# RMS norms: halves of x transposed as they become final, roots spread by a matmul, and the final norm fused with the one behind it

### What does this kernel compute?

```python
for l in range(DEPTH):                       # first block
    h = rmsnorm(x, norm_g[l])
    ...                                      # three mixers
    x = x + mixed @ w_out[l]
x = rmsnorm(x, final_norm_g)

for layer in range(DEPTH):                   # second block
    if layer == N_A_LAYERS:
        shared = shared_mla_kv(x, kv_norm_g, ...)
    x = x + 0.5 * swiglu(rms_norm(x, norm_g[layer, 0]), ffn_w13[layer, 0], ffn_w2[layer, 0])
    h = rms_norm(x, norm_g[layer, 1])
    ...                                      # convolution or attention, and memory attention
    x = x + concatenate([y_mix, y_mem]) @ w_out[layer]
    x = x + 0.5 * swiglu(rms_norm(x, norm_g[layer, 2]), ffn_w13[layer, 1], ffn_w2[layer, 1])

def rms_norm(x, g):
    return x * rsqrt(mean(x * x, axis=-1) + EPS) * g
```

### What does the change do?

Eight norms are built in another way. TensorE transposes the halves of x (128 tokens by 512 features) by plain transposes; for token tile 0 these stand ahead of the last product of w_out (or the last two products of w2), for tile 1 behind it. ScalarE squares each half on its own, and evicts the transposed blocks with the gain. The inverse roots (128x1) are spread to a 128x128 PSUM tile by one matmul for each token tile, and VectorE multiplies the evicted features by it. In three feed-forward stages the sums of the first weight chunks are taken ahead of the residual additions and in tiles of their own, and in all four the first chunk's products start half by half, with the fourth product drawn ahead of the third. The final norm of the first block is not finished before the next norm starts: x times the final gain is normed directly, with both sums of squares folded into one root, and x itself is scaled afterwards.

Lines that are taken out of the functions shown above are left out here, unless they stand beside their replacement.

```diff
+def norm_transposes_pe(e, g, key, x, ready, t):
     S = g.nm
+    for t, s in parts_of(ready, t):
+        e.wait_ge(*ready[t, s])
+        bank = g.banks.take(S, key, t, s)
+        for free in g.banks.free(key, t, s):
+            e.wait_ge(*free)
+        for k in range(4):
+            m = e.transpose(bank[:, k * P:(k + 1) * P], x[:, t, (4 * s + k) * P:(4 * s + k + 1) * P], g.const("eye"))
+        m.then_inc(*S.pe.up(key, "features", t, s))
+def norm_root_pe(e, g, key, t):
     S = g.nm
+    bank = g.banks.take(g.nr, key, "roots", t)
+    for free in g.banks.free(key, "roots", t):
+        e.wait_ge(*free)
+    e.wait_ge(*S.dve.at(key, "root", t))
+    e.matmul(bank[:, 0:P], g.nm_root[:, t:t + 1].to_broadcast([P, P]), g.const("eye"), start=True,
+             stop=True, skip_group_check=True).then_inc(*S.pe.up(key, "roots", t))
+def norm_pe(e, g, key, x, ready, root0):
+    yield
+    if root0:
+        norm_root_pe(e, g, key, 0)
+    norm_transposes_pe(e, g, key, x, ready, 1)
+    yield
+    norm_root_pe(e, g, key, 1)
...
+def norm_square_act(e, g, key, x, ready, t):
+    S = g.nm
+    for t, s in parts_of(ready, t):
+        e.wait_ge(*ready[t, s])
+        if t:
+            e.wait_ge(*S.act.at(key, "sum", 0, s))
+        e.activation(x_half(view(g.nm_sq, (1, D)), 0, s), x_half(x, t, s), ACT.Square, scale=D ** -0.5,
+                     accum_out=g.nm_ss[:, 2 * t + s:2 * t + s + 1]).then_inc(*S.act.up(key, "sum", t, s))
+def norm_gains_act(e, g, key, out, gain, t, s):
+    S = g.nm
+    e.wait_ge(*S.pe.at(key, "features", t, s))
+    bank = g.banks.get(key, t, s)
+    for k in range(4):
+        a = e.activation(out[:, 4 * s + k, t * P:(t + 1) * P], bank[:, k * P:(k + 1) * P], ACT.Copy,
+                         scale=g.col(gain, 4 * s + k))
+    a.then_inc(*S.act.up(key, gain, t, s))
...
+def norm_act(e, g, key, x, ready, out, gain, first=False, keep=False):
+    yield
+    norm_sqrt_table_act(e, g)
+    norm_square_act(e, g, key, x, ready, 0)
+    norm_root_act(e, g, key, ready, 0)
     if first:
         e.wait_ge(g.vectors_sem, 16)
+    yield
+    for t, s in parts_of(ready, 0):
+        norm_gains_act(e, g, key, out, gain, t, s)
+    yield
+    norm_square_act(e, g, key, x, ready, 1)
+    norm_root_act(e, g, key, ready, 1)
+    yield
+    for t, s in parts_of(ready, 1):
+        yield
+        norm_gains_act(e, g, key, out, gain, t, s)
+    if not keep:
+        norm_empty_act(g, key)
...
+def norm_eps_dve(e, g, key, ready, t):
+    S, s = g.nm, parts_of(ready, t)[0][1]
+    first = g.nm_ss[:, 2 * t + s:2 * t + s + 1]
+    e.wait_ge(*S.act.at(key, "sum", t, s))
+    e.tensor_scalar(first, first, EPS, None, ALU.add).then_inc(*S.dve.up(key, "eps", t))
+def norm_root_act(e, g, key, ready, t):
+    S, (first, last) = g.nm, (s for _, s in parts_of(ready, t))
+    e.wait_ge(*S.dve.at(key, "eps", t))
+    e.wait_ge(*S.act.at(key, "sum", t, last))
+    e.activation(g.nm_root[:, t:t + 1], g.nm_ss[:, 2 * t + last:2 * t + last + 1], ACT.Sqrt,
+                 bias=g.nm_ss[:, 2 * t + first:2 * t + first + 1]).then_inc(*S.act.up(key, "square root", t))
+def norm_root_dve(e, g, key, t):
+    S, root = g.nm, g.nm_root[:, t:t + 1]
+    e.wait_ge(*S.act.at(key, "square root", t))
+    e.reciprocal(root, root).then_inc(*S.dve.up(key, "root", t))
+def norm_scale_dve(e, g, key, out, gain, t, s):
     S = g.nm
+    z = out[:, 4 * s:4 * s + 4, t * P:(t + 1) * P]
+    roots = g.banks.get(key, "roots", t)[:, 0:P].unsqueeze(1).to_broadcast([P, 4, P])
+    e.wait_ge(*S.pe.at(key, "roots", t))
+    e.wait_ge(*S.act.at(key, gain, t, s))
+    e.tensor_tensor(z, z, roots, ALU.mult).then_inc(*S.dve.up(key, gain, t, s))
...
+def norm_dve(e, g, key, ready, out, gain, keep=False):
+    for t, s in parts_of(ready, 0):
+        yield
+        norm_scale_dve(e, g, key, out, gain, t, s)
+    yield
+    norm_eps_dve(e, g, key, ready, 1)
+    norm_root_dve(e, g, key, 1)
+    for t, s in parts_of(ready, 1):
+        yield
+        norm_scale_dve(e, g, key, out, gain, t, s)
+    if not keep:
+        norm_roots_empty_dve(g, key)
+    yield
...
@@ residual_pe, the last pair of k tiles
             t, s = i // 2, i % 2
+            if k0 + 2 >= k_tiles and i == 3:
+                norm_transposes_pe(e, g, key, x, ready, 0)
+                norm_root_pe(e, g, key, 0)
             for k in range(2):
                 m = e.matmul(banks[i], src[:, k0 + k, t * P:(t + 1) * P], w[:, k, s * 512:(s + 1) * 512],
                              start=k0 + k == 0, stop=k0 + k == k_tiles - 1, skip_group_check=True)
...
+def residual_norm_dve(e, g, wname, key, out, gain):
+    ready = residual_ready(g, wname)
+    residual_add_dve(e, g, wname, 0)
+    residual_add_dve(e, g, wname, 1)
+    norm_eps_dve(e, g, key, ready, 0)
+    norm_root_dve(e, g, key, 0)
+    residual_add_dve(e, g, wname, 2)
+    norm_scale_dve(e, g, key, out, gain, 0, 0)
+    residual_add_dve(e, g, wname, 3)
+    norm_eps_dve(e, g, key, ready, 1)
+    norm_scale_dve(e, g, key, out, gain, 0, 1)
+    norm_root_dve(e, g, key, 1)
+    norm_scale_dve(e, g, key, out, gain, 1, 0)
+    norm_scale_dve(e, g, key, out, gain, 1, 1)
+    norm_roots_empty_dve(g, key)
+def residual_final_norm_dve(e, g, wname, key, out, gain):
+    for i in range(2):
+        residual_add_dve(e, g, wname, i)
+        final_gain_dve(e, g, 0, i)
+    final_sums_dve(e, g, 0)
+    norm_root_dve(e, g, key, 0)
+    residual_add_dve(e, g, wname, 2)
+    final_gain_dve(e, g, 1, 0)
+    norm_scale_dve(e, g, key, out, gain, 0, 0)
+    residual_add_dve(e, g, wname, 3)
+    final_gain_dve(e, g, 1, 1)
+    final_sums_dve(e, g, 1)
+    norm_scale_dve(e, g, key, out, gain, 0, 1)
+    norm_root_dve(e, g, key, 1)
+    norm_scale_dve(e, g, key, out, gain, 1, 0)
+    norm_scale_dve(e, g, key, out, gain, 1, 1)
+    norm_roots_empty_dve(g, key)
...
+def final_square_act(e, g, t, s):
+    e.wait_ge(*residual_ready(g, f"w_out{DEPTH - 1}")[t, s])
+    e.activation(x_half(g.fn_sq, t, s), x_half(g.x3, t, s), ACT.Square, scale=D ** -0.5,
+                 accum_out=g.fn_ss[:, 2 * t + s:2 * t + s + 1]).then_inc(*g.fn.act.up("sum", t, s))
+def final_norm_act(e, g, key, ready, out, gain):
+    norm_sqrt_table_act(e, g)
+    for t in range(TT):
+        for s in range(2):
+            final_square_act(e, g, t, s)
+        norm_square_act(e, g, key, g.x_gained, ready, t)
+        norm_root_act(e, g, key, ready, t)
         if t:
+            final_root_act(e, g)
+        for s in range(2):
+            norm_gains_act(e, g, key, out, gain, t, s)
+    norm_empty_act(g, key)
+def final_gain_dve(e, g, t, s):
     e.wait_ge(g.final_sem, 16)
+    e.wait_ge(*residual_ready(g, f"w_out{DEPTH - 1}")[t, s])
+    e.tensor_tensor(x_half(g.x_gained, t, s), x_half(g.x3, t, s), g.final_gain[:, s * HALF:(s + 1) * HALF], ALU.mult
+                    ).then_inc(*g.fn.dve.up("gained", t, s))
+def final_sums_dve(e, g, t):
+    F, S = g.fn, g.nm
+    squares, first = g.fn_root[:, t:t + 1], g.nm_ss[:, 2 * t:2 * t + 1]
+    e.wait_ge(*F.act.at("sum", t, 0))
+    e.wait_ge(*F.act.at("sum", t, 1))
+    e.scalar_tensor_tensor(squares, g.fn_ss[:, 2 * t:2 * t + 1], EPS, g.fn_ss[:, 2 * t + 1:2 * t + 2], ALU.add, ALU.add
+                           ).then_inc(*F.dve.up("squares", t))
+    e.wait_ge(*F.dve.now())
+    e.wait_ge(*S.act.at("f00", "sum", t, 0))
+    e.scalar_tensor_tensor(first, squares, EPS, first, ALU.mult, ALU.add).then_inc(*S.dve.up("f00", "eps", t))
+def final_root_act(e, g):
+    e.wait_ge(*g.nm.dve.at("f00", "eps", 1))
+    e.activation(g.fn_root, g.fn_root, ACT.Sqrt).then_inc(*g.fn.act.up("root"))
+def final_x_dve(e, g):
+    e.wait_ge(*g.fn.act.at("root"))
+    e.reciprocal(g.fn_root, g.fn_root).then_inc(*g.fn.dve.up())
+    e.wait_ge(*g.fn.dve.now())
     for t in range(TT):
+        e.tensor_scalar(g.x3[:, t, :], g.x_gained[:, t, :], g.fn_root[:, t:t + 1], None, ALU.mult).then_inc(
+            *g.fn.dve.up("x", t))
...
@@ ffn_pe: first chunk, last products
                 e.wait_ge(*free)
         e.wait_ge(*g.w.loaded(f"{f}w13", c))
-        products = ((first[:, 2, :], a[0][0], x[0][0], None), (first[:, 0, :], a[0][1], x[1][0], None),
-                    (first[:, 1, :], s2, t2, (f, "t2")), (last[:, 3, :], s4, x[1][1], None),
-                    (last[:, 1, :], s1, t1, (f, "t1")), (last[:, 2, :], a[1][1], t4, (f, "t4")),
-                    (last[:, 0, :], s3, t3, (f, "t3")))
-        for i, (out, left, right, ready) in enumerate(products):
-            if i == 2:
+        normed = [[g.nm.dve.at(f, gain, t, k) for t in range(2)] for k in range(2)]
+        products = [(first[:, 2, :], a[0][0], x[0][0], normed[0][0]), (first[:, 0, :], a[0][1], x[1][0], normed[1][0]),
+                    (first[:, 1, :], s2, t2, dve.at(f, "t2")), (last[:, 3, :], s4, x[1][1], normed[1][1]),
+                    (last[:, 1, :], s1, t1, dve.at(f, "t1")), (last[:, 2, :], a[1][1], t4, dve.at(f, "t4")),
+                    (last[:, 0, :], s3, t3, dve.at(f, "t3"))]
```

(130 more changed lines are left out.)

130 lines of the change are left out of this document (51 added, 79 removed).

### Where does the old version spend its time?

The page is one execution under the profiler, slowest core; times in us unless marked ns, Lnnn a source line. Parts: engine busy times, 40 slices in busy tenths (PEclk is TensorE's granted clock), DMA queues, the critical chain, the costliest instruction groups (busy, mean ns, idle before and its releaser), DMA issues.

```text
span 3031.4 us, 45199 instructions
## 1 busy us (share of the span) xinstructions
PE 2975.9 (98%) x18944; PEld 2457.4 (81%) x18944; DVE 1645.8 (54%) x3430; ACT 709.9 (23%) x1344; POOL 258.2 (9%) x319
## 2 busy tenths in 40 slices
PE   8999999999999999999999999899989999999999
PEld 7888888888886888888888887895859869766894
DVE  3667566456311655756646510675147767645675
ACT  2343334234101333342334210200021010013100
POOL 1111202102000021201210200000000000000000
PEclk9999999999999999999999999999999999999999
DMA  6233322333343432233323335344335544432443
GB/s 238 90 114 104 128 92 96 114 125 115 100 157 125 138 112 87 82 128 128 104 98 127 88 119 195 128 169 163 139 111 169 173 159 168 167 114 108 153 168 125
DMA packets 154074, 395.56 MB, mean 130 GB/s; under 512 B 90352, under 2 KB 106992, under 8 KB 109968
## 3 DMA queue, kind: packets, MB, share of 16 engines
q1 hardware_dynamic: 51696, 367.94, 34.4%
q10 hardware_dynamic: 100608, 19.93, 3.2%
q0 software_dynamic: 1568, 4.79, 0.5%
HBM read 380.04 MB, written 12.59 MB: 130 GB/s over the span
## 4 chain that ended last, share of the span: by engine, by line
PE 92%; DVE 3%; DMA 2%; ACT 1%; issue 1%; ACTq 0%; POOL 0%; DVEq 0%
PE bank L418 29%; PE bank L2012 18%; PE bank L1835 8%; PE bank L2030 7%; PE bank L435 7%; PE bank L1898 4%; PE bank L1439 2%; PE bank L2041 1%; PE bank L1011 1%; PE bank L758 1%; PE bank L778 1%; PE bank L1721 1%; PE bank L1103 1%; PE bank L1025 1%; DMA rw_direction<-scores_scratch 1%; PE bank L891 1%
## 5 line engine op out<-in xcount | busy, mean ns | idle before, releaser
L418 PE MATMUL bank<-h_features,weight_ring 128*128 128x256 f32 x4192 | 954.1, 382 | 2.0 <-DVE h_features L530 1.0
L418 PEld LDWEIGHTS bank<-h_features,weight_ring 128*128 128x128 f32 x4192 | 782.5, 190 | 120.5 <-issue 14.9
L435 PE MATMUL bank<-weight_ring,h_features 128*128 128x256 f32 (+1 forms) x896 | 204.4, 379 | 0.8 <-ACT rt_qk L1738 0.8
L435 PEld LDWEIGHTS bank<-weight_ring,h_features 128*128 128x128 f32 x896 | 164.0, 190 | 26.4 <-ACT rt_qk L1738 2.8
L2012 PE MATMUL bank<-h_features,weight_ring 128*128 128x128 f32 x1408 | 172.0, 275 | 6.1 <-DVE h_features L530 6.1
L2012 PEld LDWEIGHTS bank<-h_features,weight_ring 128*128 128x128 f32 x1408 | 164.3, 192 | 6.9 <-DVE h_features L530 6.9
L2083 ACT COPY mem_normed<-bank 128x128 f32<-128x128 f32 x88 | 23.5, 267 | 482.2 <-PE bank L2012 470.8
L1835 PE MATMUL bank<-y_features,weight_ring 128*128 128x256 f32 x512 | 121.0, 386 | 0.0
L2168 DVE TENSOR_TENSOR mem_normed<-mem_normed,bank 128x256 f32<-128x256 f32 x88 | 37.1, 421 | 130.5 <-PE bank L2012 130.5
L1835 PEld LDWEIGHTS bank<-y_features,weight_ring 128*128 128x128 f32 x512 | 94.0, 190 | 13.9 <-issue 1.3
L2012 PE MATMUL bank<-h_features,y_hgrn_features 128*128 128x128 f32 x704 | 93.0, 275 | 0.0
(11 more groups left out here) (542 smaller groups left out, 4863.8 us busy)
## 6 DMA issues: line engine op xcount, KB each, us to landing
weight_ring<-in_w_in SPq DMA_DIRECT2D x146, 1024.0 KB, 5.0
weight_ring<-in_f00w SPq DMA_DIRECT2D x33, 1024.0 KB, 4.8
weight_ring<-in_f01w SPq DMA_DIRECT2D x33, 1024.0 KB, 4.9
weight_ring<-in_f10w SPq DMA_DIRECT2D x33, 1024.0 KB, 4.8
weight_ring<-in_f11w SPq DMA_DIRECT2D x33, 1024.0 KB, 4.8
weight_ring<-in_w_b SPq DMA_DIRECT2D x16, 1024.0 KB, 4.8
weight_ring<-in_w_out SPq DMA_DIRECT2D x16, 1024.0 KB, 4.9
weight_ring<-in_conv_in SPq DMA_DIRECT2D x10, 1024.0 KB, 4.9
```

The lines of the kernel that those rows point to most:

```text
L418: m = e.matmul(bank[:, j, :], w[:, k, j * P:(j + 1) * P], x[:, k, :], start=k == 0, stop=k == kt - 1, skip_group_check=True)
L435: m = e.matmul(bank[:, t * n:(t + 1) * n], x[:, k, t * P:(t + 1) * P], w[:, k, :], start=k == 0, stop=k == kt - 1, skip_group_check=True)
```

### What were the times without the change?

| what | value |
| --- | --- |
| median of 3 runs | 3036.07 us (3033.51 to 3036.55) |
| span of the profiled execution | 3031.4 us |
| TensorE matmul busy | 2975.9 us, 98% |
| TensorE weight load busy | 2457.4 us, 81% |
| VectorE busy | 1645.8 us, 54% |
| ScalarE busy | 709.9 us, 23% |
| chain that ended last | PE 92%, DVE 3%, DMA 2%, ACT 1% |
| mean DMA traffic | 130 GB/s |

### What happened to the run time?

Slower: a run takes 0.73% more time than it did.

The changed kernel takes 3058.1 us (median of 4 runs, 3056.18 to 3064.45), the kernel before 3034.79 us in the same comparison. The ratio is 1.0073 with a 95% interval of 1.0056 to 1.0091: it is slower by 0.73%. The profiled execution took 3057.79 us.

What follows compares the result with a forecast made beforehand. The prediction took the kernel as bound by TensorE, waiting behind a stage's last product for the norm's relay between four engines. Gains of 2 + 7.5 + 8 + 1 = 18.5 us gave 3018 us, 8 times in 10 between 3009 and 3028 us.

Steps and rivals of the forecast that it cites:

- the longer relay: Rival: 16 ScalarE gain evictions and a pass cost the saving plus 1 to 2 us per norm; about 3047 us; slower: 0.04.
- The double norm at the end of the first block: Behind the first block's second w_out, two norms in a row (14.3 us gap) become one relay; 8 us gained.
- 2.5 us at each of three feed-forward norms: Tile 0's half hides under the last product, and one or two more products run before the inputs' sums; 7.5 us together.
- 1 us at the second norm of the first block: Behind the first w_out, a 6.4 us gap; tile 1 still exposes 5 to 6 us, so 1 us gained.
- 1 us at the two woven norms: Memory products already fill the gap at the convolution's norm, so little to give; 1 us for both woven norms together.
- 1 us at the first norm: One of the first block's two mixer norms, each forecast to gain 1 us with only tile 1 exposed.
- The sum: All gains over the eight norms: 2 + 7.5 + 8 + 1 = 18.5 us.

### Why was the prediction wrong?

A gain of 18.5 us was forecast (3018 us), and the kernel lost 23 us (3058.1 us). The main cause is a line of the change that the prediction passed over: the feed-forward stage's w13 products take the PSUM banks in another order, so that the last chunk of w13 holds the bank which w2's first product needs. TensorE waits 2.74 us for VectorE to empty it, at each of four stages (11.0 us in all). Taken alone in the kernel before, that line costs 21.6 us by the medians (3054.43 against 3032.82 us, ratio 1.0074, interval 1.0049 to 1.0100). With w2's accumulators moved on by one bank, the whole change takes 3042.43 us, 1.0036 times the kernel before in place of 1.0073. In the trace of the changed kernel the handover costs 17.0 of the 24.6 us by which its span is longer: 3.0 us at each of the four stages, and 1.7 us more in the three where the granted clock falls to 1.2 GHz behind the wait.

The step that failed is the list of what the change adds. It named the longer relay (all gains on ScalarE, then a pass on VectorE) and not the bank order, though the diff shows it in one line: the handover entered the sum at nothing and measured 17.0 us. Point by point:

- **The double norm at the end of the first block was forecast to give 8 us: right.** The gap behind the last w_out product fell from 14.3 to 3.7 us. From there to the second weight chunk it is 11.3 us after and 20.6 us before, and 2.2 us of transposes, root and a wait now stand ahead of the last product; the net is 7.2 us.
- **2.5 us at each of three feed-forward norms: right for two, wrong for the third.** The two behind w_out2 gained 2.4 us each. At the second layer's first stage the second chunk waits 2.03 us for a bank that the norm keeps for a second gain (`kv_norm_g`; by the code it is bank 7, with the spread roots of token tile 1), the clock is low meanwhile, and 1.4 us are lost. The time to the first product shrank as forecast (7.4 to 4.4 us), but what counts is when the second chunk starts.
- **1 us at the second norm of the first block: the gap shrank by 1.6 us** (6.4 to 4.8 us), but 1.1 us of transposes and root now stand ahead of the last product, and TensorE comes out of the gap at a low clock (0.67 from 970 to 975 us); 1.2 us are lost.
- **1 us at the two woven norms: wrong.** They cost 4.6 and 2.1 us. Products of the memory attention had filled the gap, so there was little to save; now TensorE waits 2.10 us in each of them, and what waits is a transpose of the memory tokens, which does not use the normed x. By the code it needs PSUM bank 4, where the new norm has put the spread roots of token tile 0, and VectorE gives that bank free only at the end of its pass for both tiles. So this too is a bank that two neighbours share, and not the longer relay alone that the prediction had as its rival, at 1 to 2 us for each norm; no run moves that bank, so it is read from code and trace. In the convolution's stage the change also rewrites the order of issue, which the cut diff leaves out: four steps of the memory attention stand ahead of the norm's products in place of seven. What that order adds there is not separated; in the attention's stage TensorE's order is as before, and the wait is the same.
- **1 us at the first norm: wrong, and the second cause of the loss.** With w2's accumulators moved on by one bank, the kernel takes 3045.4 us with the new first norm and 3034.69 us with the old one put back, on the same chip, 10.7 us more. Nothing runs ahead of that norm, so there is no product under which half of it could hide. ScalarE now evicts tile 0 before it squares tile 1, TensorE waits 2.82 us for the second root, and the clock is at half over much of 13 to 20 us (0.54): 3.2 us. The larger part comes behind it, 7.8 us up to 400 us. A read of the scores lands later, TensorE waits 1.83 us where it had waited 0.25 us, and the clock is at half from 207 to 217 us (0.51).
- **The sum.** In the trace of the changed kernel the other seven norms together gain 2.7 us (7.2 + 2 x 2.4 - 1.2 - 4.6 - 2.1 - 1.4). With handover and first norm repaired the kernel is the same as before: ratio 1.0005, interval 0.9993 to 1.0017, so from 2 us faster to 5 us slower, and in its trace the seven norms cancel to 0.2 us. So the forecast of 18.5 us was not just a gain with a hidden cost on top; even without the two largest losses the norms gave nothing that can be measured. Of the 43 us between the forecast and the trace of the changed kernel, 17 are the handover, 12 the first norm, 8 the woven norms, 4 the second layer's first feed-forward norm and 2 the second norm of the first block.

A common thread is the clock. Over the whole trace the granted clock stands at half for 68.3 us after and for 34.1 us before; at half speed the 34 us more are worth, by estimate, some 17 us of the 24.6. The Trainium skill, "TensorE: Matmul & The Clock Gate", in its section "Terms", puts the cost at that time multiplied by one half. The trace agrees: the three handovers with 3.4 us of half clock behind them cost 4.7 us each, and the one with none 3.0 us. The Trainium skill, "TensorE: Matmul & The Clock Gate", in its section "A second HAM failure mode: psum-queue depth-cycling", tells of a kernel where cycling through PSUM banks left short idle stretches, over and over, between which the clock fell and rose. The handover here is a neighbour of it and not the same: one wait of 2.74 us in a whole stage, with 0.58 as the mean clock of the four microseconds behind the first of them.

What stays open is why the read of the scores takes longer behind the new first norm. A start that was 1.3 us late did not bring it about (3035.88 us, ratio 1.0007, clock 1.00 in that stretch); the 3 us by which the changed kernel is late there were not tried.

### What carries over to other kernels?

When a change moves a ring of PSUM banks, write out which banks the stage's last products hold and which bank the next stage's first product takes: one step of rotation made TensorE wait 2.74 us at each handover. Ask the same of every bank that a new step takes in a woven stage. Before counting what an earlier norm saves, ask at each place what had filled the gap: a woven stage gave nothing and lost 4.6 us, and the first norm, with no product ahead of it, lost 10.7 us. For a kernel that is bound by TensorE, count each new short wait together with the clock behind it.

### What did the runs show of the hardware that was not expected?

- Waits of 1.8 to 2.8 us inside otherwise busy work were followed by stretches at half clock that cost from 1.7 us (behind 2.74 us) to more than the wait itself: behind 1.83 us of wait the clock was at 0.51 for 10 us, which is some 5 us.
- It isn't the same behind each such wait: of the four waits of 2.7 us ahead of w2, three were followed by a low clock and one was not; with the bank order changed alone, two were and two were not.
- A long stretch at half clock also came with no long wait ahead: in the kernel that only squares the second tile three times in its first norm, the clock was at 0.51 from 2758 to 2785 us, and TensorE had been idle for 0.94 us of the 18 us before. It cost that run 12.5 us and stands in no other trace.
- One read of scores from DRAM took 12.07 to 12.63 us to land in three traces with the old first norm and 13.51 to 13.65 us in the three with the new one, though the code around it is the same.
